# A recurrence stage in which the two heads of a pair are issued one after the other instead of tile by tile in turn, and one copy moves to VectorE

## The edit

In BA, M, KA, Q, G, F and Y the loop over the two heads moves outside the loop over tiles: all products of head 0 are issued, then all of head 1, each a bank (or a half of its partitions) at a time. The order in which banks are filled follows, and VectorE masks them in that order. The addition X1 (identity plus BA) stands right behind M of its head, ahead of the next pair's decays, and no longer behind them. The copy of T2 from PSUM goes from ScalarE to VectorE, where it stands behind the decays. The norm sums of the next pair's keys are issued by TensorE one level of the chain earlier, ahead of M4. The first level's product M4 waits for ScalarE's M2 and VectorE's T2.

```diff
@@ -1840,8 +1840,8 @@
     both = lambda s: [f"{s}{j}" for j in J]
 
     fills = ([("TA", "A"), ("TB", "A"), ("TK", "A"), ("TV", "A")] +
-             [(f"{s}{j}", "D") for s in ("BAa", "BAb", "M", "KAa", "KAb") for j in J] +
-             [(f"{s}{j}", eng) for j in J for s, eng in (("M2", "A"), ("T2", "A"), ("AV", "A"))] +
+             [(f"{s}{j}", eng) for j in J for s, eng in (("BAa", "D"), ("BAb", "D"), ("M", "D"), ("KAa", "D"), ("KAb", "D"))] +
+             [(f"{s}{j}", eng) for j in J for s, eng in (("M2", "A"), ("T2", "D"), ("AV", "A"))] +
              [(f"{s}{j}", eng) for j in J for s, eng in (("M4", "A"), ("T4", "A"), ("X2", "D"))] +
              [(f"{s}{j}", eng) for j in J for s, eng in (("M8", "A"), ("T8", "A"), ("X4", "D"))] +
              [(f"{s}{j}", eng) for j in J for s, eng in (("M16", "A"), ("X8", "D"))] +
@@ -1850,10 +1850,10 @@
     number = {name: n for n, (name, _) in enumerate(fills)}
     taken_by = dict(fills)
     BANKS = 7
-    dve_names = ([f"{s}{j}" for s in ("BAa", "BAb", "M", "KAa", "KAb") for j in J] +
-                 both("X1") + both("X2") + both("X4") + both("X8") + both("X16") + ["Q", "Ga", "Gb"])
+    dve_names = ([f"{s}{j}" for j in J for s in ("BAa", "BAb", "M", "X1", "KAa", "KAb")] +
+                 both("T2") + both("X2") + both("X4") + both("X8") + both("X16") + ["Q", "Ga", "Gb"])
     act_names = (["TA", "TB", "TK", "TV"] +
-                 [f"{s}{j}" for j in J for s in ("M2", "T2", "AV")] + [f"{s}{j}" for j in J for s in ("M4", "T4")] +
+                 [f"{s}{j}" for j in J for s in ("M2", "AV")] + [f"{s}{j}" for j in J for s in ("M4", "T4")] +
                  [f"{s}{j}" for j in J for s in ("M8", "T8")] + both("M16") + both("P") + ["Fa", "Fb", "Y"])
     pool_names = [f"{s}{j}" for s in ("Bm", "Km") for j in J] + ["q_decayed", "G_decayed"]
     pe_names = [name for name, _ in fills]
@@ -1938,27 +1938,14 @@
 
         @block.tensor
         def _(e):
-            def free(name, it):
+            def fill(name, it, emit, *needs):
+
                 n = number[name]
                 if n >= BANKS:
                     e.wait_ge(*taken(fills[n - BANKS][0], it))
-
-            def fill(name, it, emit, *needs):
-                free(name, it)
                 for need in needs:
                     e.wait_ge(*need)
                 pe.mark(emit(bank_of(name)), name)
-
-            def fill_both(s, it, tiles, out, lhsT, rhs):
-
-                for j in J:
-                    free(f"{s}{j}", it)
-                for t in tiles:
-                    for j in J:
-                        rows, cols = slice(HD * j, HD * j + HD), slice(t * P, (t + 1) * P)
-                        last = e.matmul(out(bank_of(f"{s}{j}"), t), lhsT(rows, cols), rhs(rows, cols), start=True, stop=True)
-                        if t == tiles[-1]:
-                            pe.mark(last, f"{s}{j}")
 
             def over_tiles(out_cols, operands):
                 def emit(b):
@@ -1994,29 +1981,35 @@
                 fill("TB", it, turn(f["bh"]), made_dve.at("bh", it))
                 fill("TK", it, turn(f["kh"]), made_dve.at("kh", it))
                 fill("TV", it, turn(f["v"]), made_v.at(it + 1))
-                e.wait_ge(*made_dve.at("rh", it))
-                for s, lhs in (("BA", "bh"), ("M", "bh"), ("KA", "kh")):
-                    if s == "M":
-                        fill_both("M", it, range(NT), lambda b, t: b[:, t * P:(t + 1) * P],
-                                  lambda rows, cols: ar[rows, 0, cols], lambda rows, cols: f["bh"][rows, cols])
-                        continue
-                    for half in range(2):
-                        fill_both(f"{s}{'ab'[half]}", it, (2 * half, 2 * half + 1),
-                                  lambda b, t: b[:, (t % 2) * 2 * P:(t % 2 + 1) * 2 * P].rearrange("p (a f) -> p a f", a=2),
-                                  lambda rows, cols: f[lhs][rows, cols], lambda rows, cols: ar[rows, :, cols])
+                for j in J:
+                    rows = slice(HD * j, HD * j + HD)
+                    for s, lhs in (("BA", "bh"), ("M", None), ("KA", "kh")):
+                        if s == "M":
+                            fill(f"M{j}", it, over_tiles(P, lambda t: (ar[rows, 0, t * P:(t + 1) * P],
+                                                                       f["bh"][rows, t * P:(t + 1) * P])))
+                            continue
+                        for half in range(2):
+                            def emit(b):
+                                for t in (2 * half, 2 * half + 1):
+                                    cols = slice(t * P, (t + 1) * P)
+                                    last = e.matmul(b[:, (t % 2) * 2 * P:(t % 2 + 1) * 2 * P].rearrange("p (a f) -> p a f", a=2),
+                                                    f[lhs][rows, cols], ar[rows, :, cols], start=True, stop=True)
+                                return last
+                            fill(f"{s}{'ab'[half]}{j}", it, emit, made_dve.at("rh", it))
                 for j in J:
                     fill(f"M2{j}", it, over_tiles(P, lambda t: (ba[j][:, t, 0, :], Ms[j][0][:, t, :])), dve.at(f"M{j}", it))
                     fill(f"T2{j}", it, over_tiles(P, lambda t: (Ms[j][0][:, t, :], ba[j][:, t, 0, :])))
                     fill(f"AV{j}", it, over_tiles(HD, lambda t: (ka[j][:, t, 0, :], tok_v[:, t, HD * j:HD * j + HD])),
                          dve.at(f"KAb{j}", it), act.at("TV", it))
+                if more:
+                    norm_sums(it, 1)
                 for n, power in enumerate((2, 4, 8)):
-                    if more and power == 4:
-                        norm_sums(it, 1)
                     for j in J:
                         now, nxt = Ms[j][(n + 1) % 2], power * 2
                         tn = Ts[j][(n + 1) % 2]
+                        t_ready = (dve if power == 2 else act).at(f"T{power}{j}", it)
                         fill(f"M{nxt}{j}", it, over_tiles(P, lambda t: (tn[:, t, :], now[:, t, :])),
-                             act.at(f"T{power}{j}", it))
+                             act.at(f"M{power}{j}", it), t_ready)
                         if nxt < 16:
                             fill(f"T{nxt}{j}", it, over_tiles(P, lambda t: (now[:, t, :], tn[:, t, :])))
                         x_ready = dve.at(f"X{power // 2}{j}" , it)
@@ -2029,16 +2022,16 @@
                          dve.at(f"X16{j}", it), act.at(f"AV{j}", it))
 
                 def q_products(b):
-                    for t in range(NT):
-                        for j in J:
+                    for j in J:
+                        for t in range(NT):
                             last = e.matmul(b[HD * j:HD * j + HD, t * P:(t + 1) * P], PP[j][:, t, 0:HD], ba[j][:, t, 1, :],
                                             start=True, stop=True)
                     return last
                 fill("Q", it, q_products, act.at("P1", it))
                 for half in range(2):
                     def emit(b):
-                        for t in (2 * half, 2 * half + 1):
-                            for j in J:
+                        for j in J:
+                            for t in (2 * half, 2 * half + 1):
                                 last = e.matmul(b[HD * j:HD * j + HD, (t % 2) * 2 * P:(t % 2 + 1) * 2 * P],
                                                 PP[j][:, t, 0:HD], bm[j][:, t, :, :].rearrange("p c k -> p (c k)"),
                                                 start=True, stop=True)
@@ -2046,24 +2039,23 @@
                     fill(f"G{'ab'[half]}", it, emit, pool.at("Bm1", it))
                 for half in range(2):
                     def emit(b):
-                        for n in range(8 * half, 8 * half + 8):
-                            t, ch = n // CPT, n % CPT
-                            out = [b[HD * j:HD * j + HD, (n % 8) * HD:(n % 8 + 1) * HD] for j in J]
-                            for j in J:
-                                e.matmul(out[j], bm[j][:, t, ch, :], PP[j][:, t, HD:P], start=True, stop=False)
-                            for j in J:
-                                last = e.matmul(out[j], km[j][:, t, ch, :], tok_v[:, t, HD * j:HD * j + HD],
+                        for j in J:
+                            for n in range(8 * half, 8 * half + 8):
+                                t, ch = n // CPT, n % CPT
+                                out = b[HD * j:HD * j + HD, (n % 8) * HD:(n % 8 + 1) * HD]
+                                e.matmul(out, bm[j][:, t, ch, :], PP[j][:, t, HD:P], start=True, stop=False)
+                                last = e.matmul(out, km[j][:, t, ch, :], tok_v[:, t, HD * j:HD * j + HD],
                                                 start=False, stop=True)
                         return last
                     fill(f"F{'ab'[half]}", it, emit, pool.at("Km1", it))
 
                 def outputs(b):
-                    for t in range(NT):
```

(28 more changed lines are left out.)

## The program it belongs to

```python
def rwkv7_scan(r, w, k, v, a_vec, b_vec):
    """S_t = S_{t-1} diag(w_t) + (S_{t-1} a_t) b_t^T + v_t k_t^T ;  y_t = S_t r_t.  Inputs (B,S,H,N)."""
    def step(state, inp):
        rt, wt, kt, vt, at, bt = inp
        sa = jnp.einsum('bhvk,bhk->bhv', state, at)
        state = state * wt[:, :, None, :] + sa[..., None] * bt[:, :, None, :] + vt[..., None] * kt[:, :, None, :]
        return state, jnp.einsum('bhvk,bhk->bhv', state, rt)
    s0 = jnp.zeros((B, H, N, N), jnp.float32)
    _, y = lax.scan(step, s0, (tm(r), tm(w), tm(k), tm(v), tm(a_vec), tm(b_vec)))
    return y.transpose(1, 0, 2, 3)
```

## The kernel as it stood

| | us |
|---|---|
| median of 3 runs | 2532.0 |
| lowest, highest | 2529.87, 2535.4 |
| the profiled execution's own time | 2535.4 |
| its span | 2533.4 |
| PE busy in the span | 2363.3 (93%) |
| DVE busy, ACT busy | 1040.8 (41%), 889.7 (35%) |
| stage with the change, 1171.5 to 1345.0 of the span: length | 173.5 |
| PE, DVE, ACT, POOL busy in that stage | 162.46, 106.42, 71.35, 64.55 |
| mean granted TensorE clock, span / that stage | 0.959 / 1.00 |

### Its profile

One profiled execution on the slowest core, in us unless ns is written; L12 is line 12 of the kernel. 1 busy time (PEld: TensorE's weight loads), 2 busy tenths in 40 slices (PEclk: granted clock), 3 DMA queues, 4 the chain that ended last, 5 costly groups with the idle time before them and its releaser, 6 DMA issues. The chain is left out here.

```text
span 2533.4 us, 34292 instructions
## 1 busy us (share of the span) xinstructions
PE 2363.3 (93%) x14126; PEld 1962.1 (77%) x14126; DVE 1040.8 (41%) x1501; ACT 889.7 (35%) x1551; POOL 247.6 (10%) x331
## 2 busy tenths in 40 slices
PE   5999999999999987887997999999998989999997
PEld 5787778888888966675885888888876778888886
DVE  2332216454344423436666544333533345333333
ACT  4343334343223331324342322222345553322223
POOL 3100000000000002001330300000321003100001
PEclk8999999999999996798999999999999999999998
DMA  3321104333333220220000323333223103333330
GB/s 111 99 59 50 44 24 119 90 92 92 100 100 92 71 55 1 75 60 1 1 1 24 91 85 106 100 92 92 76 59 82 40 21 97 90 110 97 95 92 34
DMA packets 352714, 178.41 MB, mean 70 GB/s; under 512 B 43878, under 2 KB 348180, under 8 KB 352572
## 3 DMA queue, kind: packets, MB, share of 16 engines
q1 hardware_dynamic: 350780, 172.15, 24.2%
q0 software_dynamic: 1792, 4.24, 0.6%
HBM read 171.35 MB, written 2.11 MB: 68 GB/s over the span
## 5 line engine op out<-in xcount | busy, mean ns | idle before, releaser
L469 DVE TENSOR_TENSOR w_lo<-w,w_hi 128x1024 fp32r<-128x1024 f32 (+2 forms) x328 | 399.0, 1221 | 464.8 <-ACT w_hi L462 464.3
L462 ACT ACTIVATE w_hi<-w 128x1024 fp32r<-128x1024 f32 (+2 forms) x328 | 336.4, 1030 | 367.1 <-PE acc L488 225.4
L486 PE MATMUL acc<-act_hi,w_hi 128*128 128x512 f32 (+1 forms) x1152 | 420.4, 365 | 17.6 <-DVE act_lo L795 9.5
L487 PE MATMUL acc<-act_lo,w_hi 128*128 128x512 f32 (+1 forms) x1152 | 417.2, 362 | 0.0
L488 PE MATMUL acc<-act_hi,w_lo 128*128 128x512 f32 (+1 forms) x1152 | 416.8, 362 | 0.0
L486 PE MATMUL bank<-act_hi,w_hi 128*128 128x512 f32 (+1 forms) x920 | 349.7, 380 | 21.8 <-DVE act_lo L795 8.6
L488 PE MATMUL bank<-act_hi,w_lo 128*128 128x512 f32 (+1 forms) x920 | 339.6, 369 | 0.0
L487 PE MATMUL bank<-act_lo,w_hi 128*128 128x512 f32 (+1 forms) x920 | 338.4, 368 | 0.0
L486 PEld LDWEIGHTS acc<-act_hi,w_hi 128*128 128x128 f32 x1152 | 219.6, 191 | 54.8 <-DVE w_lo L469 14.2
L488 PEld LDWEIGHTS acc<-act_hi,w_lo 128*128 128x128 f32 x1152 | 219.5, 191 | 33.1
L487 PEld LDWEIGHTS acc<-act_lo,w_hi 128*128 128x128 f32 x1152 | 219.5, 191 | 32.7
(11 more groups left out here) (429 smaller groups left out, 3128.4 us busy)
## 6 DMA issues: line engine op xcount, KB each, us to landing
w<-in_ffn_w_gate_up SPq DMA_DIRECT2D x88, 512.0 KB, 3.8
w<-in_w_in SPq DMA_DIRECT2D x41, 512.0 KB, 4.0
w<-in_w_up SPq DMA_DIRECT2D x32, 512.0 KB, 4.0
w<-in_w_down SPq DMA_DIRECT2D x32, 512.0 KB, 3.7
w<-in_ffn_w_down SPq DMA_DIRECT2D x32, 512.0 KB, 3.6
w<-in_even_w_in SPq DMA_DIRECT2D x28, 512.0 KB, 3.9
w<-in_ffn_w_down SPq DMA_DIRECT2D x16, 384.0 KB, 3.1
w<-in_w_out SPq DMA_DIRECT2D x8, 512.0 KB, 3.6
```

The lines of the kernel that those rows point to most:

```text
L462: e.activation(self.split_of(part)[0][:, 0:part.n], w.raw[part.g % w.LOADS][:, 0:part.n], ACT.Copy)\
L469: e.tensor_tensor(w_lo[:, 0:part.n], w.raw[part.g % w.LOADS][:, 0:part.n], w_hi[:, 0:part.n].bitcast(F32), ALU.subtract).then_inc(w.lo.sem, 1)
L486: e.matmul(s.acc, *first, start=(k == 0), stop=False)
L487: e.matmul(s.acc, *second, start=False, stop=False)
```

## A guess before measuring

The prediction took the order of PE's own instructions to bound the stage. It summed 2532 + 51 (lost overlap) - 4.5 (XT wait) + 4 (new waits), rounded down a little to 2580 us, range 2564 to 2592.

## On the chip

The kernel now needs 1.1% more time.

| | before | after |
|---|---|---|
| median, us | 2533.7 | 2560.88 |
| lowest, highest | 2529.87, 2536.97 | 2558.68, 2563.64 |
| ratio, 95% interval | | 1.0111 [1.0098, 1.0124] |
| span of the profiled execution | 2533.4 | 2562.7 |
| PE busy in the span | 2363.3 | 2394.3 |

The account below looks back on a forecast made before the run.

Parts of the forecast that it names:

- What bounds the stage: In the stage of 173.5 us, PE busy for 162.46: the order of PE's own instructions sets its end.
- the doubling of the products: BA, M, KA from 4.54 to about 9.1 us, Q, G, F, Y from 8.23 to about 16.5: 51 us for four pairs.
- the forecast's own sum: Whole kernel: 2532 + 51 - 4.5 + 4, rounded down a little for work that fills waits, to 2580 us.
- The time given back: PE's wait of 1.50 us for XT goes in three pairs as X1 moves ahead of the decays: 4.5 us.
- the new waits: Earlier norm sums wait for ScalarE's square, later levels longer for the square root: 1 to 2 us per pair, about 4.
- The forecast's rival: Half-array products: 56 ns is an instruction's own cost, nothing lost, 4.5 us back, 2528 us; chances 0.03 faster, 0.03 within 0.2%.

## Looking back

### Why the prediction had the direction right and the size wrong

**The main cause.** The slowdown comes from issuing the two heads of a pair one after the other in the half-array products. With the order of heads changed alone, X1, T2 and the norm sums left as they were, the kernel took 2561.4 us against 2531.4 (ratio 1.0116, 1.0099 to 1.0133); the full change gave 2560.9 against 2533.7 (ratio 1.0111). In the trace BA, M and KA, whose operands take half of TensorE's rows, grew from 4.54 to 8.13 us, and Q, G, F and Y, whose results take half of its columns, from 8.23 to 12.72: together 8.08 us in each of four pairs, 32.3 us. Products of the two heads use different rows or columns of TensorE's array, and stream at the same time when they are issued close together. The Trainium skill, page "TensorEngine Tiling (Array Packing)", section "Key Properties", says that different tiles of the array can work in parallel, and the trace agrees: sixteen recorded instructions of M take 0.89 us in turn, and eight of one head take the same 0.89 us.

**What bounds the stage: right.** The forecast was that the order of PE's own instructions sets the end of the stage. The stage grew by 30.4 us and PE's busy time in it by 31.1.

**The step that failed: the doubling of the products, 12.8 us a pair or 51 in all.** The prediction took it that head by head each recorded instruction costs what a full-array one costs, with no overlap left. It is so inside a head, but not around a change of head. In the trace after, head 1's first BA instruction starts at 1230.45, together with head 0's fifth KA of eight, while three more of head 0 still wait. So around this change four instructions of one head overlap with four of the other, worth 0.9 us at 0.22 us each. BA to KA, with one change of head, took 8.13 us and not 9.08, twice the time before; Q to Y, with eleven changes, among them many of shorter instructions, took 12.72 and not 16.46. That is 8.1 us a pair where 12.8 were forecast, 32 us where 51 were. With 32 in place of 51 the forecast's own sum gives 2564 us, 3 above the 2561 measured. The rule was tested by the length of the runs: with the heads changing after every four recorded instructions the kernel took 2532.3 us against 2532.1 and lost nothing; after every eight it took 2541.8. Head by head in Q, G, F and Y alone took 2550.1 us, 18 more, and there Q and G, whose runs are eight and four, cost 0.1 us a pair and F and Y, whose runs are 32 and 16, the other 4.4.

**The time given back and the new waits: near in sum, with one cause not seen.** Forecast were 4.5 us back because the addition X1 (identity plus BA) moves ahead of the next pair's decays, and 4 us of new waits: 0.5 us back. The waits for X1's result XT that went were 5.6 us, as the first pair's was 2.59 us and not 1.50; the two new ones named below come to 5.3. The stretch from M2 to Q, the chain of full products between the two groups, is 2.0 us shorter over four pairs (29.46, 28.38, 28.37 and 25.04 us before; 28.21 three times and 24.65 after). The new waits are the ones named: 0.99 us for ScalarE's square ahead of the norm sums, and 1.22 instead of 0.46 us ahead of M16. The copy of T2 was forecast to come about when M4 wants it. In truth it is late by nearly as much as the square: head 0's copy ends at about 1242.2, and M4 starts at 1242.52, 7.53 us behind M2. With the order alone changed M4 starts 5.41 us behind M2; of the 2.12 us between, 0.96 are the norm sums themselves, which PE only does earlier.

Not seen was that slower products are themselves what frees VectorE: with the order alone this stretch falls to 26.25 us in the second pair, as VectorE starts the next pair's decays 0.72 us behind the products and not 2.60, and the wait for XT vanishes without X1 being moved. So moving X1, T2 and the norm sums gave nothing in the changed kernel; in the profiled stretches it cost 1.96 us in the second pair (28.21 against 26.25), and 5.7 us in the whole stage (202.1 against 196.4, with 171.8 before). The times of the whole programs, 2560.9 and 2561.4 us, do not show these 5.7 us, so their effect on the total stays open.

**What the other parts cost by themselves.** With the old order of heads kept, the same parts made the kernel 13 us slower (2545.3 against 2532.1). X1 then makes VectorE's masks of KA late, the product AV, which needs them, waits 1.86 us, and the granted clock falls to 0.50 for about 3.4 us behind the wait in each looped pair. Moving X1 alone cost 7.4 us (2538.8 against 2531.4). Where the clock held, in the third pair, it cost nothing; in the second, where it fell, 1.63 us; in the fourth, where no wait for XT had stood before, 1.76. Behind the slow products of the changed kernel AV has no such wait, and the stage runs at 1.00. Costs of two parts of one change do not add: 30 us for the order and 13 for the rest make 27 together, and in the profiled stages 24.6 and 11.4 make 30.3.

**The other side.** The forecast's rival, that neighbours of different heads hardly overlap and the kernel takes 2528 us, is refuted: BA to KA would have stayed at 4.54 us and took 8.13.

### What to carry to other kernels

Two half-array matmul streams, in different rows or columns of TensorE, should be issued close together, but need not alternate: here runs of four recorded fp32 instructions (two products) per stream cost nothing, eight cost 0.4% of the program, and a whole head at a time 1.1%. When costing a loss of overlap, count the changes of stream as well as the instructions, since each change gives some of it back. And look at what a slower engine does for its neighbour: a wait in the trace (here 1.50 us for XT) may vanish by itself when the producer slows down, and a fix for it may then be worth nothing. Look at the trace for it: with runs of eight, where the products were slower too, the same wait grew to 1.97 us.

### What the runs showed of the hardware that was not expected

Matmuls of one row group started ahead of earlier ones of another: at 1230.45 a product of head 1 starts while three of head 0, earlier in the program, start at 1230.66, 1230.88 and 1231.09. The Trainium skill, page "TensorE: Matmul & The Clock Gate", section "The mechanism", says that matmuls start and end strictly in program order. The recorded starts here differ from that, and the time of the whole group agrees with them: 8.13 us, where in strict order only one instruction of 0.22 us could overlap at the change, and the group would take 8.86, an estimate from 9.08 less 0.22. Here the measurement decides. Three were passed in this trace; whether more can be is not shown.

Behind a wait of 1.86 us the granted clock fell from 1.00 to 0.50 in the second pair of the kernel with X1 moved, and not in the third, with the same wait and the same 2.05 us of PE work ahead of it. In the kernel before it held at 1.00 behind a wait of 2.59 us in the first pair. So the length of a wait alone does not tell whether the clock falls. The Trainium skill, page "TensorE: Matmul & The Clock Gate", section "What's actually happening", says that the chip watches activity in windows that run freely; one wait met and one missed would fit that, but no run here shows it. The ten runs of the kernel with X1 moved spread over 10.5 us.
